# Scan differences from a TensorE broadcast in PSUM instead of a DMA broadcast, and a longer second front

## The edit

For groups 1 to 3 the trip of the running sums through DRAM is gone. TensorE instead multiplies each head's column of `dtA`, repeated along the free axis, by the triangle of ones, which lays the head's running sums over all 128 partitions in PSUM; four heads make one bank, so a tile has four parts. ScalarE reads them from PSUM into `seg`, then takes the same exponential as before. Group 0 keeps the load. The second front goes from slots 22..204 to 11..222, the later two keep their 252 slots but lie 18 slots later, and what is tied to their end (ring growth, gates) moves with it.

```diff
-GROW_U, GROW_V = 721, 684
+GROW_U, GROW_V = 735, 696
+SEG_PARTS = 4
 def scan_steps(t):
-    return [("b_seg", t)] + halves("b_turn") + ...
+    sums = [("b_seg", t)] if t < GT else [("b_seg", t, i) for i in range(SEG_PARTS)]
+    return sums + halves("b_turn") + ...
 def front_steps(g):
-        out += silu + bias + c + [("y_n", g)] + z + first[:1] + mixed + first[1:] + second + ...
+        out += silu + bias + c + [("y_n", g)] + z + first[:SEG_PARTS] + mixed + first[SEG_PARTS:] + second + ...
-PACE = dict(... y_n=9.0, b_turn=1.2, ...)
+PACE = dict(... y_n=9.0, b_seg=1.4, b_turn=1.2, ...)
-FRONT_SPANS = [(22, 204), (204, 456), (456, 708)]
-GATE_AT = [722 + 40 * t for t in range(LAST)]
+FRONT_SPANS = [(11, 222), (222, 474), (474, 726)]
+GATE_AT = [740 + 38 * t for t in range(LAST)]
     late = query_steps(0, [2, 3])
-        put(2 + 18 * i // len(late), step)
+        put(1 + 9 * i // len(late), step)
 # plan_banks
+        elif kind == "b_seg" and at[0] >= GT:
+            plan.take(step, pool, 1, 1)
 # sync_program: for g > 0 no store of csT to cs_rows, and no
-        if lt:
-            filled(("b_diag", t - 1, 1))
-        else:
-            sp.wait_ge(k.pv_done, k.pv_no["c_v", g, 1, len(c_units(g, 1)) - 1] + 1)
-        sp.dma_start(k.seg.rearrange("p h l -> p (h l)"), src).then_inc(k.seg_in, 16)
 # scalar_program
+    def b_seg_part(t, i):
+        g, lt = divmod(t, GT)
+        b, ps, copied_ = filled(("b_seg", t, i))
+        if i == 0 and lt == 0:
+            act.wait_ge(k.pv_done, k.pv_no["c_v", g, 1, len(c_units(g, 1)) - 1] + 1)
+        elif i == 0:
+            filled(("b_diag", t - 1, 1))
+        heads = B_HEADS // SEG_PARTS
+        for j in range(heads):
+            hd = i * heads + j
+            at = lt * B_HEADS + hd
+            last = act_fn(k.seg[:, hd, :], ps[:, j * P:(j + 1) * P], ACT.Relu, bias=k.cs[:, at:at + 1], scale=-1.0)
+        last.then_inc(copied_, 1)
+        if i == SEG_PARTS - 1:
+            act.wait_ge(copied_, b.done)
+            act_fn(k.seg, k.seg, ACT.Exp, scale=-1.0).then_inc(k.seg_exp, 1)
 # vector_program, dt_soft: dtA is kept until the group's last part is laid
+        if g >= 2:
+            filled(("b_seg", g * GT - 1, SEG_PARTS - 1))
 # tensor_program
+    def b_seg(t, i):
+        ps, filled = open_(("b_seg", t, i))
+        heads = B_HEADS // SEG_PARTS
+        for j in range(heads):
+            at = t % GT * B_HEADS + i * heads + j
+            last = mm(ps[:, j * P:(j + 1) * P], k.dtA[:, at:at + 1].broadcast_to([P, P]), k.tri[:], start=True, stop=True)
+        last.then_inc(filled, 1)
```

More of the change, by code:

```diff
@@ L176, in scan_steps @@
     halves = lambda kind: [(kind, t, c) for c in range(B_GROUPS)]
-    return [("b_seg", t)] + halves("b_turn") + [("b_cb", t)] + halves("b_off") + halves("b_diag") + halves("b_state")
+    sums = [("b_seg", t)] if t < GT else [("b_seg", t, i) for i in range(SEG_PARTS)]
+    return sums + halves("b_turn") + [("b_cb", t)] + halves("b_off") + halves("b_diag") + halves("b_state")
 def o_order(g):
@@ L215, in front_steps @@
     else:
-        out += silu + bias + c + [("y_n", g)] + z + first[:1] + mixed + first[1:] + second + [("z_silu", g)] + gates + [("b_n", g * GT, GT)]
+        out += silu + bias + c + [("y_n", g)] + z + first[:SEG_PARTS] + mixed + first[SEG_PARTS:] + second + [("z_silu", g)] + gates + [("b_n", g * GT, GT)]
         out += turned[0] + turned[1] + o + [("n2", g * GT, GT)]
@@ L227 @@
 PACE = dict(n1=9.0, n1_t=1.2, p=4.7, a_k=0.7, a_turn=1.2, c_turn=1.2, a_s=0.9, a_t=1.2, a_v=0.9, c_s=1.2, c_u=1.2, c_v=0.9, x=3.7,
-            dt=1.8, cs=0.4, z=4.7, y_n=9.0, b_turn=1.2, b_cb=1.0, b_off=4.0, b_diag=3.5, b_state=0.6, y_t=1.2, b_n=12.0, o=4.7, n2=10.0,
+            dt=1.8, cs=0.4, z=4.7, y_n=9.0, b_seg=1.4, b_turn=1.2, b_cb=1.0, b_off=4.0, b_diag=3.5, b_state=0.6, y_t=1.2, b_n=12.0, o=4.7, n2=10.0,
             n2_t=1.2, q_t=1.2, q_s=1.2)
@@ L385, in plan_banks @@
     copies_of = dict(akv=3, aq=2, ck=2, cq=2, cv=1)
-    singles = dict(n1_t=1, a_k=GT, a_turn=1, c_turn=1, a_t=1, c_u=1, x=3, z=1, dt=1, cs=5, b_turn=2, b_cb=2, b_off=1, b_diag=1,
+    singles = dict(n1_t=1, a_k=GT, a_turn=1, c_turn=1, a_t=1, c_u=1, x=3, z=1, dt=1, b_turn=2, b_cb=2, b_off=1, b_diag=1,
                    b_state=1, y_t=1, n2_t=1, q_t=1, q_s=1, rows=1, w_turn=1, g_p=1, g_t=1)
@@ L414, in plan_banks @@
             plan.take(step, pool, 2, 2 if kind == "a_s" else 1)
+        elif kind == "b_seg" and at[0] >= GT:
+            plan.take(step, pool, 1, 1)
+        elif kind == "cs":
+            plan.take(step, pool, 1, 4 if at[0] else 5)
         elif kind == "a_v" and at[1] == 0:
@@ L597, in __init__ @@
         self.scores = dram("scores", (TILES * PH, P, 2 * PK))
-        self.cs_rows = dram("cs_rows", (TILES * B_HEADS, P))
+        self.cs_rows = dram("cs_rows", (GT * B_HEADS, P))
         self.ext_rows = dram("ext_rows", (C_HEADS, C_NEAR + P))
@@ L636, in __init__ @@
          self.raw_full, self.conv_full, self.silu_full, self.dt_soft, self.dt_exp, self.dt_done, self.dtA_full, self.tables_full,
-         self.cs_out, self.seg_in, self.seg0_in, self.seg1_in, self.seg_exp, self.seg_rel, self.m_full, self.xend_full, self.off_added, self.state_full,
+         self.cs_out, self.seg0_in, self.seg1_in, self.seg_exp, self.seg_rel, self.m_full, self.xend_full, self.off_added, self.state_full,
          self.z_full, self.gated, self.n2_root, self.n2_rs, self.un_full, self.un_kept,
@@ L647, in __init__ @@
             "raw_full conv_full silu_full dt_soft dt_exp dt_done dtA_full tables_full "
-            "cs_out seg_in seg0_in seg1_in seg_exp seg_rel m_full xend_full off_added state_full "
+            "cs_out seg0_in seg1_in seg_exp seg_rel m_full xend_full off_added state_full "
             "z_full gated n2_root n2_rs un_full un_kept "
@@ L799, in seg_rows @@
     def seg_rows(t):
-        g, lt = divmod(t, GT)
-        sp.wait_ge(k.cs_out, 16 * (g + 1))
+        sp.wait_ge(k.cs_out, 16)
         src = k.cs_rows[t * B_HEADS:(t + 1) * B_HEADS, :].rearrange("h l -> (h l)").partition_broadcast(P)
-        if g == 0:
-            sp.dma_start(k.seg_early[t].rearrange("p b n -> p (b n)"), src).then_inc(k.seg1_in if t else k.seg0_in, 16)
-            return
-        if lt:
-            filled(("b_diag", t - 1, 1))
-        else:
-            sp.wait_ge(k.pv_done, k.pv_no["c_v", g, 1, len(c_units(g, 1)) - 1] + 1)
-        sp.dma_start(k.seg.rearrange("p h l -> p (h l)"), src).then_inc(k.seg_in, 16)
+        sp.dma_start(k.seg_early[t].rearrange("p b n -> p (b n)"), src).then_inc(k.seg1_in if t else k.seg0_in, 16)
     def stream_in(t):
@@ L865, in sync_program @@
                 load_c_bias(g, i + 2)
-        elif kind == "cs":
+        elif step == ("cs", 0):
             copied(step)
-            sp.dma_start(k.cs_rows[at[0] * GT * B_HEADS:(at[0] + 1) * GT * B_HEADS, :], k.csT[:]).then_inc(k.cs_out, 16)
+            sp.dma_start(k.cs_rows, k.csT[:]).then_inc(k.cs_out, 16)
         elif step == ("x", 0, 7):
@@ L871, in sync_program @@
             seg_rows(1)
[L872 to L875, removed]
         elif kind == "y_t" and at[0] == "b" and at[1] % GT == GT - 1 and at[2]:
@@ L1125, in cs @@
         n = GT * B_HEADS
-        if g:
-            act.wait_ge(k.cs_out, 16 * g)
         act_fn(k.cs[:], ps[:, 0:n], ACT.Copy).then_inc(copied_, 1)
-        act_fn(k.csT[:], ps[0:n, P:2 * P], ACT.Copy).then_inc(copied_, 1)
+        if g == 0:
+            act_fn(k.csT[:], ps[0:n, P:2 * P], ACT.Copy).then_inc(copied_, 1)
         act_fn(k.from_start[:], ps[:, 0:n], ACT.Exp).then_inc(copied_, 1)
@@ L1150, in y_n @@
             act_fn(part, part, ACT.Copy, scale=k.ms[:, 2 + i:3 + i]).then_inc(k.yn_full, 1)
+    def b_seg_part(t, i):
[14 more added lines that the diff above has]
+            act_fn(k.seg, k.seg, ACT.Exp, scale=-1.0).then_inc(k.seg_exp, 1)
     def b_seg(t):
[L1153 to L1156, removed]
+        act.wait_ge(k.seg1_in if t else k.seg0_in, 16)
         lt, seg = t % GT, k.seg_of(t)
@@ L1332, in scalar_program @@
         elif kind == "b_seg":
-            b_seg(*at)
+            (b_seg if at[0] < GT else b_seg_part)(*at)
         elif kind == "b_cb":
@@ L1544, in cs @@
         n = GT * B_HEADS
-        dve.wait_ge(copied_, b.begin + 4)
+        dve.wait_ge(copied_, b.begin + (3 if g else 4))
         tt(k.to_end[:], ps[:, 2 * P:2 * P + n], k.cs[:], ALU.subtract).then_inc(copied_, 1)
@@ L1717, in add_values @@
             return
-        dve.wait_ge(k.stored, 16 * (LAST - 1))
+        dve.wait_ge(k.stored, 16 * LAST)
         for half in range(2):
@@ L2021, in cs @@
         mm(ps[:, 0:n], k.tri[:], k.dtA[:], start=True, stop=True)
-        mm(ps[0:n, P:2 * P], k.dtA[:], k.tri[:], start=True, stop=True)
+        if g == 0:
+            mm(ps[0:n, P:2 * P], k.dtA[:], k.tri[:], start=True, stop=True)
         mm(ps[:, 2 * P:2 * P + n], k.ones[:], k.dtA[:], start=True, stop=True).then_inc(filled, 1)
+    def b_seg(t, i):
```

(3 more changed lines are left out.)

## What the kernel has to compute

```python
da_cs = jnp.cumsum(dt * a, axis=2)
seg = da_cs[:, :, :, None, :] - da_cs[:, :, None, :, :]
decay = jnp.exp(jnp.where(causal, seg, -jnp.inf))
cb = jnp.einsum("bclhn,bcshn->bclsh", cm, bm) * decay
y_diag = jnp.einsum("bclsh,bcshp->bclhp", cb, xdt)
...
# PEER, per block of tokens
ue = jnp.take(expert_u, it, axis=0)
ve = jnp.take(expert_v, it, axis=0)
act = jax.nn.gelu(jnp.einsum("td,ted->te", xt, ue), approximate=False) * gt
return jnp.einsum("te,ted->td", act, ve)
```

## The kernel as it stood

| | before |
|---|---|
| median of three runs | 3421.67 us |
| the profiled execution's own time | 3421.12 us |
| span of its profile | 3419.4 us |
| granted TensorE clock, mean | 0.81 of full speed |
| TensorE busy | 2391.2 us (70%) |
| VectorE busy | 2208.8 us (65%) |
| ScalarE busy | 821.2 us (24%) |
| GpSimd busy | 1961.5 us (57%) |
| moved by DMA | 1297.54 MB, mean 379 GB/s |

### Profiler output for the unedited kernel

The page is one execution under the profiler, slowest core; times in us unless marked ns, Lnnn a source line. Parts: engine busy times, 40 slices in busy tenths (PEclk is TensorE's granted clock), DMA queues, the critical chain, the costliest instruction groups (busy, mean ns, idle before and its releaser), DMA issues. The chain is left out here.

```text
span 3419.4 us, 33893 instructions
## 1 busy us (share of the span) xinstructions
PE 2391.2 (70%) x10824; PEld 1166.7 (34%) x10824; DVE 2208.8 (65%) x5390; ACT 821.2 (24%) x2007; POOL 1961.5 (57%) x2064
## 2 busy tenths in 40 slices
PE   8999497868877777757878777657835554555436
PEld 5754255533333444322333454322311111111101
DVE  1344878766556887685566887676557777677750
ACT  2442233331232233221132233221111111111100
POOL 0001556546555666575665666575677777777763
PEclk9999798778989877878989887878966676777768
DMA  5436999989999999999999999999999999999995
GB/s 188 155 106 239 385 401 417 330 328 399 420 419 420 420 406 406 388 399 420 420 419 420 419 415 398 387 395 420 418 419 419 419 419 419 419 419 419 419 419 233
DMA packets 353239, 1297.54 MB, mean 379 GB/s; under 512 B 39192, under 2 KB 61984, under 8 KB 333608
## 3 DMA queue, kind: packets, MB, share of 16 engines
q0 software_dynamic: 294912, 1073.87, 78.0%
q1 hardware_dynamic: 58152, 221.51, 16.5%
HBM read 1274.57 MB, written 24.20 MB: 380 GB/s over the span
## 5 line engine op out<-in xcount | busy, mean ns | idle before, releaser
L942 POOL DMA_INDIRECT u_ring<-peer_u,idx_u x882 | 842.9, 956 | 1020.7 <-DVE dots L1700 515.9
L1700 DVE CUSTOM_DVE_ANT_0 u_ring<-u_ring,ps 128x1024 f32<-128x1024 f32 x882 | 1060.8, 1217 | 434.9 <-DMA u_ring<-peer_u,idx_u 426.2
L2147 PE MATMUL ps<-v_ring,spread 128*32 128x512 f32 x3744 | 652.7, 831 | 650.7 <-DMA v_ring<-peer_v,idx_v 650.7
L956 POOL DMA_INDIRECT v_ring<-peer_v,idx_v x936 | 897.5, 959 | 318.8 <-issue 268.3
L2147 PEld LDWEIGHTS ps<-v_ring,spread 128*32 128x32 f32 x3744 | 132.7, 135 | 988.2 <-issue 985.7
L1885 PE MATMUL ps<-front 128*128 128x512 f32 x1024 | 457.6, 602 | 1.2 <-ACT front L1201 1.0
L1885 PEld LDWEIGHTS ps<-front 128*128 128x128 f32 x1024 | 193.7, 193 | 264.2 <-issue 264.0
L1700 DVE CUSTOM_DVE_ANT_0 front<-front,ps 128x1024 f32<-128x1024 f32 x142 | 172.5, 1220 | 96.4 <-DMA front<-peer_u,idx_u 94.7
L2080 PE MATMUL ps<-front 128*128 128x512 f32 x512 | 225.2, 596 | 0.4 <-DVE front L1606 0.4
L2004 PE MATMUL ps<-front 128*128 128x256 f32 x768 | 181.3, 390 | 0.6 <-DVE a_max L1464 0.6
L2004 PEld LDWEIGHTS ps<-front 128*128 128x128 f32 x768 | 145.5, 195 | 46.0 <-issue 26.9
(11 more groups left out here) (256 smaller groups left out, 2957.5 us busy)
## 6 DMA issues: line engine op xcount, KB each, us to landing
front<-weight_blocks SPq DMA_DIRECT2D x140, 1024.0 KB
v_ring<-peer_v,idx_v POOLq DMA_INDIRECT x936, 16.9
u_ring<-peer_u,idx_u POOLq DMA_INDIRECT x882
front<-x SPq DMA_DIRECT2D x16, 512.0 KB, 7.1
scores<-front SPq DMA_DIRECT2D x32, 256.0 KB, 7.9
s_in<-scores SPq DMA_DIRECT2D x64, 128.0 KB
front<-c_bias_all SPq DMA_DIRECT2D x32, 192.0 KB, 5.6
front<-cs_rows SPq DMA_DIRECT2D x6, 1024.0 KB, 8.1
```

The source lines that it names most:

```text
L942: nc.gpsimd.indirect_dma_start(row, None, io["peer_u"][0], bass.IndirectOffsetOnAxis(ap=k.idx_u[:, t % 2, j:j + 1], axis=0)).then_inc(here ...
L956: nc.gpsimd.indirect_dma_start(row, None, io["peer_v"][0], bass.IndirectOffsetOnAxis(ap=k.idx_v[:, m % 2, column:column + 1], axis=0)).the ...
L1700: nc.vector.tensor_tensor_reduce(out=row, in0=row, in1=k.un_ps, scale=1.0, scalar=0.0, op0=ALU.mult, op1=ALU.add, accum_out=k.dots[:, t % ...
L2147: last = mm(k.acc_ps[32 * j:32 * j + 32, half * 512:(half + 1) * 512], centres[:, at:at + 32], row[:, half * 512:(half + 1) * 512], start= ...
```

## Expected

It took the kernel to be bound by DMA at 420 GB/s from about 340 us on. Bytes 14, group 1 starvation 10, groups 2 and 3 2, denser start -2: 24 us gained, 3398 us, range 3381 to 3415.

## Measured

New time over old: 0.9865, so faster.

| | before | after |
|---|---|---|
| median | 3421.89 us (4 runs) | 3373.64 us (4 runs, 3371.87 to 3381.35) |
| ratio | 1 | 0.9865, 95% interval 0.9848 to 0.9882 |
| span of the profile | 3419.4 us | 3371.9 us |
| moved by DMA | 1297.54 MB | 1291.23 MB |

What follows compares the result with a forecast made beforehand.

Steps and rivals of the forecast that it cites:

- Bytes: On the DMA queues: six broadcast loads of 1 MB, 6.3 MB, are removed, counted as 14 us gained.
- Matmuls off the path: In the scans of three groups: 96 added matmuls, 34 us of TensorE, 5.6 us a tile, mostly off the path.
- The rival that it named: In the scans: a tile's parts hold all four free PSUM banks, stopping TensorE and gathers; about 3445 us; slower 0.05.
- Starvation given back: DMA shortfall: a quarter of group 1's 41 us comes back, 10 us, and 2 us in groups 2 and 3.
- The denser start: At the second front's start, with the late queries in slots 1 to 9: takes back 2 us.
- The reason given for that term: In group 1: ScalarE stood 24.3 us for the second tile's rows; in-order engines stop and gathers starve, 59.1 us.

## Review

### Why the prediction had the direction right and the size wrong

The main cause of the 48 us, in three parts. First, 6.3 MB of broadcast loads were removed from queues that run at 420 GB/s: 15 us. Second, a tile's sums were counted at 5.6 instead of 0.2 in the list of costs that spreads the front over the slots, so the scan's first turns (transposes by TensorE that VectorE's products read) came five to seven slots behind the last projection instead of three or four. This one number was worth 12 us with the load still in place and 21 to 23 us with the broadcast. VectorE stood 8.5 us at the turns over the three groups instead of 35 to 43 us, and the gathers went on meanwhile. Third, the new places of the fronts (their slots, with the ring growth and gates tied to them): 15 us by themselves, with the load and the old cost, and 22 to 23 us on top of the broadcast and the new cost.

The parts overlap, and their size depends on the order. Taken as places, cost, broadcast, the steps were 15, 12 and 19 us; taken as places, broadcast, cost, they were 15, 8 and 23 us.

- **Bytes: right.** The forecast counted 14 us for the loads. With the bytes put back as copies within DRAM that nothing waits for until the end, the changed kernel took 3389.4 us instead of 3373.6 us, ratio 0.9908 instead of 0.9865, and the time short of full rate stayed about the same (294 us in the fastest of these runs, 298 us in the changed kernel). On these full queues the bytes cost what the rate says.
- **Matmuls off the path: right, and sized too high.** The forecast had 5.6 us a tile, from 350 ns a head. A tile took 3.73 us. The rival that it named, parts of a tile holding the PSUM banks, didn't show: over all three groups TensorE waited 0.2 us, once, for ScalarE to read them, and its weight loads 0.3 us.
- **Starvation given back: the step that failed.** The forecast took back a quarter of the 41 us that the DMA fell short in group 1, 10 us, and 2 us in groups 2 and 3. Measured: 22 us (41 to 19 us) and 8 to 10 us. The denser start lost 3 us from 400 to 500 us where 2 had been counted; with the start put back the rate there was 420 instead of 392 GB/s, and yet the kernel was no faster. (The slices that the forecast summed come to 406 and 83 us, not 390 and 79; the 41 us of group 1 are right.)
- **The reason given for that term was wrong too.** It was the 24.3 us that ScalarE stood for the second tile's rows. After the change, with no load left, ScalarE stood 21.4 us at the same step. Of the 24.3 us the load had at most 9.6 us (issued at 737.5, used at 747.1 us); the rest was the previous tile's scan, which the trace names only when it ends last. And ScalarE's wait there wasn't the one that stopped the gathers: VectorE's was. Before the change GpSimd's next gather stood 14.9 us for VectorE's dots, until 721.7 us, and from 720 to 740 us the DMA fell to 220 GB/s; after the change it held 419 there. Whether taking away the load's wait is worth anything beyond the bytes stays open: with new places, new cost and the same bytes, the kernel that waited for the load had the ratio 0.9921 (0.9904 to 0.9937), the one that copied the bytes aside and used the broadcast 0.9908 (0.9892 to 0.9925), 4 us with overlapping intervals. VectorE's wait at the turns was nearly the same in the two, 16.0 and 16.9 us.
- **What was overlooked** was one entry of the diff, the cost `b_seg=1.4` for each of four parts. It looks like bookkeeping for the new matmuls. With the load kept and this cost alone added to the new places, the ratio went from 0.9956 to 0.9921, VectorE's wait at the turns from 42.9 to 16.0 us; with the broadcast kept and the cost put back to 0.2 it went from 0.9865 to 0.9933, the wait from 8.5 to 42.0 us.

Each engine here goes through one list in order. In group 1, with the new places and the old cost, VectorE stood 22.0 us before one product, with dots behind it in the list, because TensorE was at the last projection and ScalarE behind it at the sums, and the turns lay behind both. The Trainium skill, "PSUM — Partial Sum Buffer", section "Engine vs sequencer instructions", says that the queues of ScalarE, VectorE and GpSimdE are strictly first in, first out; by that rule a front step laid too early holds every later dot, and the trace agrees: no dot was taken in those 22.0 us.

What stays open: whether the whole gain of the cost runs through the wait at the turns. The cost shifts other steps too, and the time doesn't follow the wait one to one: with the second front's start put back the wait was 23.1 us at the same cost, and the kernel only some 7 us slower. Open too is how the gain of the new places divides. With the second front's start and the late queries put back the ratio was 0.9886 against 0.9865, which the intervals don't separate; the later end and the shift of the two fronts behind it were not tried by themselves.

### What to carry to other kernels

Where saturated transfers feed an in-order consumer through a short ring, the place of a dependent step in the consumer's list can be worth as much as the bytes: the number that set it two or three slots further behind what it needs was worth 12 to 23 us here, the loads' bytes 15 us. So read every number of a diff that moves a step in an engine's order, not only the instructions it adds, and look for the wait of the engine that empties the ring. A wait that a profile puts down to a transfer is the transfer's only from its issue on, 9.6 of 24.3 us here; what came before has another cause.

### What was not expected of the hardware

A head's fp32 product of 128x128 shows as two matmul records of 275 ns median each (192 records for 96 heads), but 32 records end to end took 3.73 us, 117 ns each. The mean of a group overstated TensorE's time by more than a factor of two. TensorE's busy sum doesn't show the 96 products: it was 2400.3 us with them and 2400.7 us with the new places alone, without them.
